# Nine of the modulation's eighteen column pairs summed on VectorE in place of TensorE

## The chip, the cores and the metric

One core of one Trainium2 chip runs the whole program. The metric is the device time of one execution in microseconds (us); the kernel before took 1485.22 us, the median of 3 runs (1482.81 to 1487.04). Names: PE is TensorE, DVE is VectorE, ACT is ScalarE, POOL is GpSimd, SP is SyncE, whose queue issues the weight loads.

## What is computed

Two transformer blocks, one after the other, on x of 256 tokens by 1024 columns. The first block is steered by a vector c of 1024 numbers: nine vectors of 1024 columns (shift, scale and gate for three sub-layers) come from one product with a 1024 x 9216 matrix, `w_ada`.

```
mod = silu(c) @ w_ada + b_ada                       # 9 vectors of 1024
sh1, sc1, g1, sh2, sc2, g2, sh3, sc3, g3 = split(mod, 9)
u = rmsnorm(h) * (1 + sc1) + sh1
h = h + 0.5 * g1 * swiglu(u)                        # up 1024 x 5632, down 2816 x 1024  ("f1")
u = rmsnorm(h) * (1 + sc2) + sh2
h = h + g2 * hybrid_mixer(u)
u = rmsnorm(h) * (1 + sc3) + sh3
h = h + 0.5 * g3 * swiglu(u)                        # the same shapes again  ("f2")
```

After it come attention, an MLP, an mLSTM, another MLP and a last norm. The change touches only the product that makes `mod`, in f1 and f2.

## The kernel before, in words

**Weights.** All weights stream through four SBUF slots of 1 MB (`raw0` to `raw3`). SP issues the loads in one fixed order, the list `plan.loads`, one load to a slot in turn, so load n can be issued only when load n-4 has been used up; the queue waits in order, so a load also waits for all loads listed ahead of it (L557 to L578). A slab is 8 blocks of 128 rows by 256 columns. It is split into a high part `w_hi` (ACT, L1250) and a low part `w_lo` (first half of the slab by DVE in `ahead`, L1825; second half by POOL, L621), and then its slot is free. PE multiplies each block with the high and the low part of the activations (L669 and L671). `ahead(n)` splits slab n+1; ACT and DVE call it at the place of slab n in their own programs.

**The modulation.** `w_ada` is worked off in 18 pairs p of 512 columns. Each pair is two loads of 1 MB, halves a = 0 and 1, of four 128-row blocks each. `ada_sums(p)` on PE (L639) multiplies each block with a 32-column operand whose one used column is silu(c); four blocks go to four 32-row strips of a PSUM bank. `row_out(p)` on ACT (L1273) copies the bank to an SBUF row tile `arow`. `mod_sums(p)` on PE (L648) takes `arow` as the stationary operand and a column of ones, which sums over the partitions and turns the row to a column. `mod_out(p)` on DVE (L1834) adds the bias.

**f1, ups.** For i in 0 to 10 there are two slabs, (i, 0) and (i, 1). On DVE each i is: `ahead`, `mid_low` (L1945, from i = 1), `total` (L1904, which empties the PSUM banks), `ahead`, `total`, then the product `mt` (L1956). On PE, after i = 1, 3, 5, 7, 9 come `ada_sums` of pairs 4 to 8 and one i later their `mod_sums`. The two loads of a pair stand in the list behind the slab after their i (`due`).

**f1, downs.** For g in 0 to 3 there are three slabs (g, 0), (g, 1), (g, 2), the last with 6 blocks, and no totals, only one residual per g (`residual`, L1925) and a `square`. `ada_sums` of pairs 9 to 12 follow g = 0 to 3 on PE; their two loads stand behind slab (g+1, 0) in the list. So the list reads: (0,0) (0,1) (0,2) (1,0) 9a 9b (1,1) (1,2) (2,0) 10a 10b (2,1) (2,2) (3,0) 11a 11b (3,1) (3,2), the mixer's first slab, 12a 12b. `mod_sums` of 9, 10, 11 follow g = 1, 2, 3; pair 12 ends the stage, then `squares` (L709), on which the norm ahead of the mixer waits.

**f2** has the same loops with one pair, 17, after i = 1. Pairs 0 to 3 are worked ahead of f1, pairs 13 to 16 in and after the mixer.

Of the kernel before, what the change touches and what calls it, by code (L numbers as in the profile page):

```python
# [132 lines left out]
class Plan:  # L133
# [39 lines left out]
        self.shared[key] = [(b, n) for b, n in uses.items() if n > self.seen[b]]  # L173
        self.seen.update(self.shared[key])

    def ada(self, p, late=True):
        both = [("ada", 2 * p), ("ada", 2 * p + 1)]
        if late:
            self.due += both
        else:  # L180
            self.loads += both
        self.group("ada", p)

    def bank(self, *key):
        return self.sums[key]
# [2 lines left out]
def make_plan(A):  # L188
    plan = Plan()
# [14 lines left out]
    def ffn(name, up, down):  # L204
        ups, downs, mods = ADA[name]
        for i in range(11):
            for t in range(2):
                plan.weight((name, i, t), up, 0, 8, i * SLAB + t * FF)
                plan.group(name, i, t)
            if i in ups:  # L210
                plan.ada(ups[i])
            if i - 1 in ups:
                plan.group("mod", ups[i - 1])
        for g in range(4):
            for q in range(3):
                plan.weight((name + "d", g, q), down, 8 * q, min(8, KF - 8 * q), g * SLAB)
            plan.group(name + "d", g)
            if g in downs:
                plan.ada(downs[g])
            if g in mods:  # L220
                plan.group("mod", mods[g])
        if 4 in mods:
            plan.group("mod", mods[4])
# [42 lines left out]
    for kind, j in MSLABS:  # L266
# [4 lines left out]
    return plan  # L271


ADA = {"f1": ({1: 4, 3: 5, 5: 6, 7: 7, 9: 8}, {0: 9, 1: 10, 2: 11, 3: 12}, {1: 9, 2: 10, 3: 11, 4: 12}),
       "f2": ({1: 17}, {}, {})}
MSLABS = ([("mqk", 0), ("mqk", 2), ("mvo", 0), ("mqk", 1), ("mvo", 1), ("mqk", 3)]
          + [("mvo", j) for j in range(2, 8)])
MSILU = (0, 2, 1, 3)
# [36 lines left out]
def build(nc, A, out):  # L315
# [11 lines left out]
    with ctx:  # L327
# [228 lines left out]
        def _(sp):  # L556
            def load(i):  # L557
                kind, n = plan.loads[i]
                r = i % SLOTS
                if i >= SLOTS:  # L560
                    before, m = plan.loads[i - SLOTS]
                    if before == "ada":
                        sp.wait_ge(s("ada_sums"), 2 * turn(m // 2) + m % 2 + 1)
                    else:
                        for h in range(2):
                            sem, count = low_ready(m, h)
                            sp.wait_ge(sem, count)
                if kind == "ada":
                    w = A["w_ada"][0].rearrange("(k p) n -> p k n", p=P)
                    p, a = divmod(n, 2)  # L570
                    sp.dma_start(raw4[r], w[:, 4 * a:4 * a + 4, p * 512:(p + 1) * 512]).then_inc(raw_loaded[r], 16)
                    return
                w, k0, nk, col, wide = plan.slabs[n]
                w = w.rearrange("(k p) n -> p k n", p=P)
                if wide:
                    sp.dma_start(raw4[r], w[:, k0:k0 + 4, col:col + 2 * SLAB]).then_inc(raw_loaded[r], 16)
                else:
                    sp.dma_start(raw[r][:, 0:nk, :], w[:, k0:k0 + nk, col:col + SLAB]).then_inc(raw_loaded[r], 16)  # L578
# [46 lines left out]
        def _(pe):  # L625
# [15 lines left out]
                    mm.then_inc(s("ada_sums"), 1)  # L641

            def mod_sums(p):
                b, before = plan.bank("ada", p)
                pe.wait_ge(bank_free[b], before + 1)
                b = open_bank("mod", p)
                for q in range(4):
                    mm = pe.matmul(bank(b)[:, q:q + 1], row_at(p)[:, q * P:(q + 1) * P], cs("ones")[:, 0:1],  # L648
                                   start=True, stop=True, skip_group_check=True)
                mm.then_inc(s("mod_sums"), 1)  # L650
# [65 lines left out]
            def ffn(name, norm, then):  # L716
                ups, downs, mods = ADA[name]
                ready = u_ready(norm)
                for i in range(11):
                    for t in range(2):  # L720
                        slab((name, i, t), (name, i, t), U, ready=ready if i == 0 else None)
                    if i in ups:
                        ada_sums(ups[i])
                    if i - 1 in ups:
                        mod_sums(ups[i - 1])
                for g in range(4):
                    for q in range(3):
                        slab((name + "d", g, q), (name + "d", g), MIDS, q, 3, (s("mid_ready"), MID[name], 2))
                    if g in mods:
                        mod_sums(mods[g])  # L730
                    if g in downs:
                        ada_sums(downs[g])
                if then not in LATE:
                    squares(then)
                if 4 in mods:
                    mod_sums(mods[4])
# [500 lines left out]
        def _(act):  # L1237
# [29 lines left out]

            def row_out(p):
                b, before = plan.bank("ada", p)
                act.wait_ge(s("ada_sums"), 2 * turn(p) + 2)  # L1270
                if turn(p) >= 2:
                    act.wait_ge(s("mod_sums"), turn(p) - 1)
                act.copy(row_at(p), bank(b)).then_inc(bank_free[b], 1)  # L1273
# [42 lines left out]
            def ffn(name, norm_name, then):  # L1316
# [9 lines left out]
                for i in range(11):  # L1326
# [6 lines left out]
                    ba, before_a = plan.bank(*a)  # L1333
                    act.wait_ge(bank_free[ba], before_a + 1)
                    act.activation(sil, mt2, ACT.Silu).then_inc(s("sil_ready"), 1)
                    if i - 1 in ups:
                        row_out(ups[i - 1])
                    low_out(b)
                mid(10)
                table(ACT.Sqrt)  # L1340
                for g in range(4):
                    for q in range(3):
                        ahead(plan.slab[(name + "d", g, q)])
                        if q == 0 and g - 1 in downs:
                            row_out(downs[g - 1])
                        if q == 1 and g and then in LATE:
                            fresh(then, (name + "d", g - 1), g - 1)
                if 3 in downs:
# [461 lines left out]
        def _(dve):  # L1810
# [20 lines left out]
            def mod_out(p):  # L1831
# [3 lines left out]
                    .then_inc(bank_free[b], 1)  # L1835
                dve.wait_ge(bank_free[b], before + 1)

            def square(c):
                sl = slice(2 * c, 2 * c + 2)
                dve.tensor_tensor(uf[:, sl, :], hT[:, sl, :], hT[:, sl, :], mul).then_inc(s("sq_ready"), 1)  # L1840
# [92 lines left out]
            def ffn(name, norm_name, gate, then):  # L1933
# [12 lines left out]
                        .then_inc(s("mid_ready"), 1)  # L1946
                for i in range(11):
                    a, b = (name, i, 0), (name, i, 1)
                    ahead(plan.slab[a])
                    if i:  # L1950
                        mid_low(i - 1)
                    total(a, mt2)
                    ahead(plan.slab[b])
                    total(b, sil2)
                    dve.wait_ge(s("sil_ready"), {"f1": 0, "f2": 11}[name] + i + 1)
                    dve.tensor_tensor(mt, sil, sil2, mul).then_inc(s("mid_f"), 1)  # L1956
                    if i - 1 in ups:
                        mod_out(ups[i - 1])
                mid_low(10)
                link(dve.tensor_scalar(gcol[:, KD:2 * KD], mod_at(gate), 0.5, None, mul))  # L1960
                for g in range(4):
                    for q in range(3):
                        ahead(plan.slab[(name + "d", g, q)])
                        if q == 1 and g - 1 in mods:
                            mod_out(mods[g - 1])
                        if q == 1 and g and then in LATE:
# [749 lines left out]
```

## Time and profile before

| | |
|---|---|
| median of 3 runs | 1485.22 us |
| the profiled execution, its own time | 1483.01 us |
| its span in the profile | 1481.2 us |
| f1, first matmul of the ups to the norm ahead of the mixer | 41.2 to 255.3 us |
| mean granted clock of PE | 0.981 |

The span is the time from the first to the last instruction; the own time has some 1.8 us around it. An engine's busy time says how long it had an instruction in work, not whether anything waited for it; that is read from the waits, and from the spacing of instructions that recur (a residual ends each down group, so the starts of two residuals are one group apart). A timeline row gives start, length, engine, line, operation, the count of merged instructions, and in brackets how long the engine had been idle and what ended that.

### The profile page before, as it was taken

The numbers are of one execution on the slowest core, as the hardware profiler recorded it, in microseconds if no ns is written. First come the engines' busy times: TensorE is split into PE (matmuls) and PEld (weight loads), VectorE is DVE, ScalarE is ACT, GpSimd is POOL, SyncE is SP. The second block draws the span as 40 slices with busy tenths as digits, with TensorE's granted clock in tenths as the row PEclk, the third lists the DMA queues.
The fourth block names the chain that finished last, engine by engine and source line by source line (L and its number), as shares of the span: only waits on it lengthen the run. The fifth ranks groups of instructions, "written<-read, shape, count | busy, mean of one in ns | idle before, by whom it ended". The sixth has DMA issues, their size and how long they took to land.

```text
span 1481.2 us, 28403 instructions
## 1 busy us (share of the span) xinstructions
PE 1396.5 (94%) x11871; PEld 1252.0 (85%) x11871; DVE 855.4 (58%) x1300; ACT 714.9 (48%) x1149; POOL 700.5 (47%) x805
## 2 busy tenths in 40 slices
PE   6999999888998998999999899879999999999998
PEld 2788877788987887978888789778899999888998
DVE  3544444686977347664544577657643585676533
ACT  1554533674444333445555546535544466555442
POOL 0555453333233223545666443336665543566653
PEclk8999999999999999999999999979999999999999
DMA  9777777553334442457555644325655544455551
GB/s 331 248 258 253 252 255 279 89 169 115 115 118 147 132 150 90 162 188 240 176 192 185 206 132 147 120 86 171 198 181 192 174 139 143 145 182 186 199 184 44
DMA packets 234445, 258.19 MB, mean 174 GB/s; under 512 B 8457, under 2 KB 211663, under 8 KB 234319
## 3 DMA queue, kind: packets, MB, share of 16 engines
q1 hardware_dynamic: 230272, 252.35, 51.8%
q10 hardware_dynamic: 4047, 4.04, 1.4%
q8 instruction: 94, 1.54, 0.4%
q14 instruction: 32, 0.26, 0.1%
HBM read 253.75 MB, written 2.62 MB: 173 GB/s over the span
## 4 chain that ended last, share of the span: by engine, by line
PE 82%; DVE 11%; ACT 4%; issue 2%; DMA 1%; POOL 0%; DVEq 0%; SPq 0%; ACTq 0%
PE ps L675 34%; PE ps L669 24%; PE ps L671 12%; PE ps L916 2%; PE ps L639 2%; DVE w_lo L1825 2%; ACT w_hi L1250 1%; PE ps L709 1%; PE ps L648 1%; PE ps L960 1%; DVE mt L2047 1%; DMA raw<-in_w_ada 1%; DVE sil L2047 1%; DVE u_hl L1882 1%; PE ps L983 0%
## 5 line engine op out<-in xcount | busy, mean ns | idle before, releaser
L621 POOL TENSOR_TENSOR w_lo<-raw,w_hi 128x256 fp32r<-128x256 f32 x800 | 699.9, 905 | 763.6 <-ACT w_hi L1250 763.6
L1250 ACT CAST w_hi<-raw 128x1024 fp32r<-128x1024 f32 (+1 forms) x408 | 411.2, 1044 | 169.0 <-PE ps L675 106.3
L669 PE MATMUL ps<-u_hl,w_hi 128*128 128x512 f32 x1216 | 431.4, 399 | 9.8 <-issue 8.1
L675 PE MATMUL ps<-u_hl,w_hi 128*128 128x256 f32 x1856 | 353.3, 291 | 11.8 <-POOL w_lo L621 3.8
L1825 DVE TENSOR_TENSOR w_lo<-raw,w_hi 128x1024 fp32r<-128x1024 f32 x204 | 267.9, 1313 | 141.2 <-ACT w_hi L1250 140.4
L671 PE MATMUL ps<-u_hl,w_lo 128*128 128x256 f32 x1216 | 340.7, 280 | 0.0
L675 PEld LDWEIGHTS ps<-u_hl,w_hi 128*128 128x128 f32 x1856 | 292.8, 194 | 27.3 <-issue 10.7
L669 PEld LDWEIGHTS ps<-u_hl,w_hi 128*128 128x128 f32 x1216 | 229.2, 188 | 72.1 <-issue 16.4
L675 PE MATMUL ps<-u_hl,w_lo 128*128 128x256 f32 x928 | 264.7, 285 | 1.3 <-issue 1.3
L671 PEld LDWEIGHTS ps<-u_hl,w_lo 128*128 128x128 f32 x1216 | 230.4, 190 | 0.3 <-issue 0.2
L675 PE MATMUL ps<-mid_hl,w_hi 128*128 128x256 f32 x1024 | 182.6, 282 | 0.0
L675 PEld LDWEIGHTS ps<-u_hl,w_lo 128*128 128x128 f32 x928 | 180.1, 194 | 0.0
L675 PEld LDWEIGHTS ps<-mid_hl,w_hi 128*128 128x128 f32 x1024 | 157.1, 188 | 0.1
L1265 ACT COPY lowp<-ps 128x256 f32<-128x256 f32 x152 | 49.2, 376 | 209.6 <-PE ps L671 209.6
L675 PE MATMUL ps<-mid_hl,w_lo 128*128 128x256 f32 x512 | 144.1, 281 | 0.0
L669 PE MATMUL ps<-mid_hl,w_hi 128*128 128x512 f32 x352 | 124.4, 395 | 1.3 <-DVE w_lo L1825 1.3
L1904 DVE TENSOR_TENSOR sil<-ps,lowp 128x256 f32<-128x256 f32 x108 | 40.8, 419 | 132.9 <-ACT lowp L1265 132.9
L671 PE MATMUL ps<-mid_hl,w_lo 128*128 128x256 f32 x352 | 99.5, 283 | 0.0
L675 PEld LDWEIGHTS ps<-mid_hl,w_lo 128*128 128x128 f32 x512 | 96.4, 188 | 0.0
L669 PEld LDWEIGHTS ps<-mid_hl,w_hi 128*128 128x128 f32 x352 | 66.1, 188 | 19.4 <-issue 2.5
L671 PEld LDWEIGHTS ps<-mid_hl,w_lo 128*128 128x128 f32 x352 | 66.2, 188 | 0.0
L639 PE MATMUL ps<-raw,cpad 128*32 128x512 f32 x288 | 38.8, 655 | 10.7 <-ACT cpad L1380 9.5
(368 smaller groups left out, 1536.5 us busy)
## 6 DMA issues: line engine op xcount, KB each, us to landing
raw<-in_mlp_w SPq DMA_DIRECT2D x64, 1024.0 KB, 5.2
raw<-in_w_ffn_up SPq DMA_DIRECT2D x44, 1024.0 KB, 5.1
raw<-in_w_ada SPq DMA_DIRECT2D x36, 1024.0 KB, 7.2
raw<-in_w_in SPq DMA_DIRECT2D x30, 1024.0 KB, 5.2
raw<-in_w_ffn_down SPq DMA_DIRECT2D x16, 1024.0 KB, 5.6
raw<-in_attn_w_in SPq DMA_DIRECT2D x12, 1024.0 KB, 4.9
raw<-in_mlstm_w_in SPq DMA_DIRECT2D x12, 1024.0 KB, 5.1
raw<-in_w_ffn_down SPq DMA_DIRECT2D x8, 768.0 KB, 4.6
```

Of the source, the lines that this page charges most:

```text
L621: pool.tensor_tensor(w_lo[half][:, kt, :], src[:, kt, :], w_hi[half][:, kt, :].bitcast(F32), ALU.subtract).then_inc(low_ready(n, h)[0], 1)
L639: mm = pe.matmul(bank(b)[32 * k:32 * k + 32, :], cpad[:, 4 * a + k, :], raw4[r][:, k, :], start=(a == 0), stop=(a == 1), skip_group_check= ...
L648: mm = pe.matmul(bank(b)[:, q:q + 1], row_at(p)[:, q * P:(q + 1) * P], cs("ones")[:, 0:1], start=True, stop=True, skip_group_check=True)
L669: pe.matmul(two(b - 10 + m), x, z, start=(first and kt == ks.start), stop=False, skip_group_check=True)
L671: mm = pe.matmul(o[:, 0:S], y, z[:, 0, :], start=False, stop=(last and kt == ks.stop - 1), skip_group_check=True)
L675: mm = pe.matmul(bank(b)[:, m * S:(m + 1) * S], a, z[c] if type(z) is tuple else z[:, c, :], start=(first and m == 0 and kt == ks.start an ...
L916: mm = pe.matmul(bank(b + j)[into(rows, n), o:o + CH], left[x, n, h, :], right(x, n, h), start=True, stop=True)
L1250: act.copy(w_hi[t % HALVES][:, 0:k, :], src).then_inc(hi_ready, 1)
L1265: op = act.copy(lowp[b != 10][:, m, :], two(b - 10 + m)[:, 1, :])
L1825: dve.tensor_tensor(w_lo[half][:, 0:k, :], src, w_hi[half][:, 0:k, :].bitcast(F32), sub)\
L1904: op = dve.tensor_tensor(dst[:, m, :], two(b - 10 + m)[:, 0, :], lowp[b != 10][:, m, :], add)
L2047: op = dve.scalar_tensor_tensor(y, x, w, y, mul, add)
```

## The change

Pairs 4 to 11 and 17 (`BY_VECTOR`) leave `ada_sums` and `row_out`. In their place a generator `rows(p, a)` on DVE makes the row as eight sums of products per pair, four per half: each takes one 128 x 512 block straight from the slot, times silu(c) of its partition, plus the row so far (the first is a product alone). Every step but the last of a half waits for its own end before DVE goes on (`link`). Steps are taken one at a time between DVE's other instructions: four per i in the ups, and in the down groups 1 to 3 three, three and two after the `ahead` of the three slabs. A slot with a half of `w_ada` is free when DVE has done its fourth step. In the ups the two halves of a pair are listed one slab apart, in i and i+1, and start one i earlier; `mod_sums` and `mod_out` come two i behind the first half. In the downs the order of the loads is as before. Pair 12 and the rest stay on PE. `row_sums` takes the place of `ada_sums` and `bank_free` in the waits of SP and PE.

```
--- before.py
+++ after.py
@@ -173,13 +173,14 @@
-    def ada(self, p, late=True):
-        both = [("ada", 2 * p), ("ada", 2 * p + 1)]
+    def ada(self, p, late=True, halves=(0, 1)):
+        parts = [("ada", 2 * p + a) for a in halves]
         if late:
-            self.due += both
+            self.due += parts
         else:
-            self.loads += both
-        self.group("ada", p)
+            self.loads += parts
+        if p not in BY_VECTOR:
+            self.group("ada", p)
@@ -208,9 +209,11 @@
             if i in ups:
-                plan.ada(ups[i])
+                plan.ada(ups[i], halves=(0,))
             if i - 1 in ups:
-                plan.group("mod", ups[i - 1])
+                plan.ada(ups[i - 1], halves=(1,))
+            if i - 2 in ups:
+                plan.group("mod", ups[i - 2])
@@ -271,8 +274,10 @@
-ADA = {"f1": ({1: 4, 3: 5, 5: 6, 7: 7, 9: 8}, {0: 9, 1: 10, 2: 11, 3: 12}, {1: 9, 2: 10, 3: 11, 4: 12}),
+ADA = {"f1": ({0: 4, 2: 5, 4: 6, 6: 7, 8: 8}, {0: 9, 1: 10, 2: 11, 3: 12}, {1: 9, 2: 10, 3: 11, 4: 12}),
        "f2": ({1: 17}, {}, {})}
+BY_VECTOR = (4, 5, 6, 7, 8, 9, 10, 11, 17)
+BY_TENSOR = (2, 3, 0, 1, 12, 13, 14, 15, 16)
@@ -560,7 +565,11 @@
                     if before == "ada":
-                        sp.wait_ge(s("ada_sums"), 2 * turn(m // 2) + m % 2 + 1)
+                        p, a = divmod(m, 2)
+                        if p in BY_VECTOR:
+                            sp.wait_ge(s("row_sums"), 2 * BY_VECTOR.index(p) + a + 1)
+                        else:
+                            sp.wait_ge(s("ada_sums"), 2 * BY_TENSOR.index(p) + a + 1)
@@ -641,8 +650,11 @@
             def mod_sums(p):
-                b, before = plan.bank("ada", p)
-                pe.wait_ge(bank_free[b], before + 1)
+                if p in BY_VECTOR:
+                    pe.wait_ge(s("row_sums"), 2 * BY_VECTOR.index(p) + 2)
+                else:
+                    b, before = plan.bank("ada", p)
+                    pe.wait_ge(bank_free[b], before + 1)
@@ -719,16 +731,14 @@
-                    if i in ups:
-                        ada_sums(ups[i])
-                    if i - 1 in ups:
-                        mod_sums(ups[i - 1])
+                    if i - 2 in ups:
+                        mod_sums(ups[i - 2])
                 for g in range(4):
                     for q in range(3):
                         slab((name + "d", g, q), (name + "d", g), MIDS, q, 3, (s("mid_ready"), MID[name], 2))
                     if g in mods:
                         mod_sums(mods[g])
-                    if g in downs:
+                    if g == 3 and g in downs:
                         ada_sums(downs[g])
@@ -1333,16 +1343,12 @@
-                    if i - 1 in ups:
-                        row_out(ups[i - 1])
...
-                        if q == 0 and g - 1 in downs:
-                            row_out(downs[g - 1])
@@ -1835,6 +1841,30 @@
+            def rows(p, a):
+                done = 2 * BY_VECTOR.index(p) + a
+                r = arrived(dve, ("ada", 2 * p + a))
+                if a == 0:
+                    dve.wait_ge(s("mod_sums"), turn(p) - 1)
+                else:
+                    dve.wait_ge(s("row_sums"), done)
+                row = row_at(p)
+                for k in range(4):
+                    x, c = raw4[r][:, k, :], cpad[:, 4 * a + k, 0:1]
+                    op = (dve.scalar_tensor_tensor(row, x, c, row, mul, add) if a or k else
+                          dve.tensor_scalar(row, x, c, None, mul))
+                    if k < 3:
+                        link(op)
+                        yield
+                op.then_inc(s("row_sums"), 1)
+                yield
+
+            def both_rows(p):
+                yield from rows(p, 0)
+                yield from rows(p, 1)
@@ -1946,21 +1976,29 @@
                     a, b = (name, i, 0), (name, i, 1)
+                    row = rows(ups[i - 1], 1) if i - 1 in ups else rows(ups[i], 0) if i in ups else iter(())
                     ahead(plan.slab[a])
                     if i:
                         mid_low(i - 1)
                     total(a, mt2)
+                    next(row, None)
                     ahead(plan.slab[b])
+                    next(row, None)
                     total(b, sil2)
+                    next(row, None)
                     dve.wait_ge(s("sil_ready"), {"f1": 0, "f2": 11}[name] + i + 1)
                     dve.tensor_tensor(mt, sil, sil2, mul).then_inc(s("mid_f"), 1)
-                    if i - 1 in ups:
-                        mod_out(ups[i - 1])
+                    next(row, None)
+                    if i - 2 in ups:
+                        mod_out(ups[i - 2])
...
                 for g in range(4):
+                    row = both_rows(downs[g - 1]) if g and g - 1 in downs else iter(())
                     for q in range(3):
                         ahead(plan.slab[(name + "d", g, q)])
+                        for _ in range((3, 3, 2)[q]):
+                            next(row, None)
                         if q == 1 and g - 1 in mods:
                             mod_out(mods[g - 1])
```

## Rows read from the trace of the kernel before

**Rows 1.** The page, parts 1, 4 and 5 (busy, ns | idle before).
```profile
PE 1396.5 (94%) x11871; PEld 1252.0 (85%) x11871; DVE 855.4 (58%) x1300; ACT 714.9 (48%) x1149; POOL 700.5 (47%) x805
...
PE 82%; DVE 11%; ACT 4%; issue 2%; DMA 1%; POOL 0%; DVEq 0%; SPq 0%; ACTq 0%
...
L1265 ACT COPY lowp<-ps 128x256 f32<-128x256 f32 x152 | 49.2, 376 | 209.6 <-PE ps L671 209.6
```

**Rows 2.** Waits of PE, 41 to 250 us (total us, times, longest).
```profile
PE ps L669 <- DVE u_hl L1882: 0.3, 1, 0.3
```

**Rows 3.** Timeline of DVE, up slabs of f1 (start us, us).
```profile
65.87 0.76 DVE L1904 TENSOR_TENSOR sil<-ps,lowp 128x256 f32<-128x256 f32 x2 [3.41 <-ACT lowp L1265]
...
73.58 0.76 DVE L1904 TENSOR_TENSOR mt<-ps,lowp 128x256 f32<-128x256 f32 x2 [3.94 <-ACT lowp L1265]
...
79.22 0.76 DVE L1904 TENSOR_TENSOR sil<-ps,lowp 128x256 f32<-128x256 f32 x2 [3.41 <-ACT lowp L1265]
...
91.21 0.76 DVE L1904 TENSOR_TENSOR sil<-ps,lowp 128x256 f32<-128x256 f32 x2 [3.31 <-ACT lowp L1265]
```

**Rows 4.** Timeline of PE, same stretch: one pair of w_ada.
```profile
65.09 1.92 PE L639 MATMUL ps<-raw,cpad 128*32 128x512 f32 x16
```

**Rows 5.** By line (ns min/median/max); the last three of 185-260 us.
```profile
L1956 DVE TENSOR_TENSOR mt<-sil,sil x22: 691/693/694, 55.4 to 778.7; 128x512 f32<-128x512 f32 x22
...
L1945 DVE TENSOR_TENSOR mid_hl<-mt,mid_hl x22: 692/1226/1232, 57.1 to 780.1; 128x512 fp32r<-128x512 f32 x22
...
L621 POOL TENSOR_TENSOR w_lo<-raw,w_hi x40: 730/738/1797, 186.2 to 249.7; 128x256 fp32r<-128x256 f32 x40
L1250 ACT CAST w_hi<-raw x24: 619/1047/1053, 184.2 to 246.5; 128x1024 fp32r<-128x1024 f32 x20, 128x512 fp32r<-128x512 f32 x4
L1825 DVE TENSOR_TENSOR w_lo<-raw,w_hi x12: 1225/1226/1774, 185.3 to 244.9; 128x1024 fp32r<-128x1024 f32 x12
```

**Rows 6.** Timeline of DVE, down groups of f1: residuals, one square.
```profile
196.71 1.79 DVE L1925 SCALAR_TENSOR_TENSOR hT<-ps,gcol,hT 128x256 f32<-128x256 f32 x4 [4.67 <-PE ps L671]
198.53 0.69 DVE L1840 TENSOR_TENSOR uf<-hT 128x512 f32<-128x512 f32 x1
...
214.20 1.79 DVE L1925 SCALAR_TENSOR_TENSOR hT<-ps,gcol,hT 128x256 f32<-128x256 f32 x4 [4.66 <-PE ps L671]
...
250.73 1.79 DVE L1925 SCALAR_TENSOR_TENSOR hT<-ps,gcol,hT 128x256 f32<-128x256 f32 x4 [4.00 <-PE ps L671]
```

**Rows 7.** Timeline of SP's queue, down groups: loads issued.
```profile
198.58 5.17 SPq L571 DMA_DIRECT2D raw<-in_w_ada  x2
206.58 9.79 SPq L578 DMA_DIRECT2D raw<-in_w_ffn_down  x3
```

**Rows 8.** DMA issues (median us to landing); a window of back-to-back loads.
```profile
raw<-in_w_ffn_up SPq DMA_DIRECT2D x44, 1024.0 KB, 5.1
...
raw<-in_w_ffn_down SPq DMA_DIRECT2D x16, 1024.0 KB, 5.6
...
204.00:210.00 6.00, 6.00 (x35) 5.24 (x35) 1.62 (x2) 1.68 (x3) 1.43 (x2) 1.00 1.04 395
```

**Rows 9.** Timelines of PE and ACT, end of f1.
```profile
251.41 1.92 PE L639 MATMUL ps<-raw,cpad 128*32 128x512 f32 x16
253.26 1.99 PE L709 MATMUL ps<-uf,cst 128*128 128x256 f32 x8
...
255.30 0.47 ACT L1282 ACTIVATE rms<-ps,cc 128x256 f32<-128x256 f32 x1 [1.31 <-PE ps L709]
```

**Rows 10.** Near the start: timeline of PE; window (PEclk third from last).
```profile
33.25 3.24 PE L639 MATMUL ps<-raw,cpad 128*32 128x512 f32 x16
...
34.00:36.00 2.00, 2.00 (x16) 0.39 (x8) 0.00 (x0) 0.00 (x0) 0.00 (x0) 0.51 1.07 375
```

**Rows 11.** Timeline of DVE, ups of f2, around pair 17.
```profile
674.92 0.76 DVE L1904 TENSOR_TENSOR sil<-ps,lowp 128x256 f32<-128x256 f32 x2 [3.42 <-ACT lowp L1265]
...
682.62 0.76 DVE L1904 TENSOR_TENSOR mt<-ps,lowp 128x256 f32<-128x256 f32 x2 [3.94 <-ACT lowp L1265]
```

More of the change, by code:

```diff
@@ L1269, in row_out @@
                 b, before = plan.bank("ada", p)
-                act.wait_ge(s("ada_sums"), 2 * turn(p) + 2)
+                act.wait_ge(s("ada_sums"), 2 * BY_TENSOR.index(p) + 2)
                 if turn(p) >= 2:
```

## The prediction, made before the result was known

> **What bounds the kernel now.** I read the page first: PE is busy 94% of the span and carries 82% of the chain that ended last, while DVE is busy 58% [rows 1]. That says that a microsecond taken from PE is worth up to a microsecond, and that DVE has room on average. An average hides stages, so I read the stage next. In f1, from 41 to 250 us, PE waits for nothing: its longest wait is 0.3 us [rows 2]. So there PE's own time is the bound, and `ada_sums` is part of it: the totals that follow slabs (1,1) and (2,0) start 7.71 us apart with a pair between them and the next two 5.64 us apart without [rows 3], so a pair costs PE 2.07 us, as its 16 matmuls show [rows 4]. Last I read the weight queue, since the change also alters who frees a slot. In the down groups each residual comes some 18 us after the last (17.49, then 36.53 for two) [rows 6], and the queue issues pair 10 at 198.58 us, right after PE has worked off pair 9 at the end of group 0, and the next down slabs only at 206.58 us [rows 7]. So there the four slots, not the transfer rate, set when a load starts.
>
> **The change part by part.** All sums stand against the profiled execution's own time, 1483.0 us; the median of the runs shown is 2.2 us above it.
>
> *Removed from PE:* nine `ada_sums` of 2.07 us: five in f1's ups, three in its downs, one in f2. The nine `row_out` on ACT go too; I cost them at nothing, since ACT stands idle for PE ahead of its copies of the banks, 209.6 us in all [rows 1]; without that cover each would be worth about a copy of twice 376 ns.
>
> *Added to DVE:* 72 instructions of 128 x 512. The nearest rows are a product of two SBUF tiles of that size, 0.69 us, and the subtraction `mid_low` of the same size, 0.69 us at best but 1.23 us as a rule, because POOL is subtracting then [rows 5]. So one step costs between 0.69 and 1.23 us; I take 0.69 where POOL idles and 1.23 where it works.
>
> *Ups of f1.* Per pair of i the period is now 25.34 us [rows 3]. After PE ends slab (i,1), DVE runs total 1.5 us (with ACT's copy ahead of it), step 0.69, `mt` 0.69, step 1.23, split 1.77: 5.8 us, and PE wants that split after 5.64. Each i without a `mod_sums` loses some 0.25 us; in the others the turning covers it (25.34 - 2.07 - 4 x 5.64 = 0.7 us). The loads fit: a half of `w_ada` is issued when the slab ahead of it is split, one slab (5.64 us) before DVE wants it, and lands in 5.1 us [rows 8]; what it is late by delays the split queued behind it on DVE, and eats DVE's slack, up to some 2 us, before PE feels it. The turnings and `mod_out` that come one i later cost nothing, since the columns are first read after i = 10. Five pairs give 5 x (2.07 - 0.25) = 9.1 us. *f2:* 7.70 us between the totals around pair 17 [rows 11], 2.06 more than without; gain 1.8 us.
>
> *Downs of f1.* Here SP's order matters. Slabs (g+1,1) and (g+1,2) are listed behind both halves of the next pair, and those need the slots of the pair before. Load 10a needs 9b's slot, and everything behind 10a in the queue waits with it. DVE frees 9b with its last two steps, which stand behind the `ahead` that splits slab (2,0); and (2,0) itself needs 9a's slot. So one group has a chain of its own. Zero is PE's end of group 0 (196.6 us):
> - residual and square to 2.6 [rows 6]; split of (1,1) 1.23, to 3.8; three steps 0.69 + 2 x 1.23, to 7.0; split of (1,2) under POOL 1.77, to 8.8; fourth step, to 9.5: 9a's slot is free;
> - (2,0) is issued, lands after 5.1 [rows 8], to 14.6; cast on ACT 1.05 and split 1.23 [rows 5], to 16.8; two steps of 1.23, to 19.3: 9b's slot is free. PE, without `ada_sums`, ended group 1 at 17.5 - 2.07 = 15.4 and waits in `mod_sums` until 19.3.
> - From there 10a, 10b and (2,1) land one behind the other. 1 MB at 395 GB/s [rows 8] is 2.65 us, so 5.1 + 2 x 2.65 = 10.4, to 29.7; cast and split, to 32.0, while PE, after 0.7 and 5.64, had ended (2,0) at 25.6; three steps 3.15, split 1.77, step 0.69, to 37.6; (3,0) lands, cast, split, two steps: 5.1 + 1.05 + 1.23 + 2.46, to 47.5: 10b's slot is free. The chain takes 28.2 us a group; PE has 36.53 / 2 - 2.07 = 16.2 us of work in it.
> - The same for group 3, to 75.7. Then pair 12, which PE still sums, can only now be issued: two loads 7.75, the last half on PE 1.0, `squares` 2.0, to 86.4.
>
> Before, `squares` ended at 255.3 us [rows 9], 58.7 after zero, with pair 12 hidden behind the last residual. So the downs lose 27.7 us. What is late next is the norm ahead of the mixer, which nothing covers, so the loss stays in the time.
>
> *The clock.* PE's waits of 4 to 7 us may be followed by the lower clock: near the start, at a granted clock of 0.51 (1.2 GHz), a pair took 3.24 us in place of 1.92 [rows 10, 4]. In groups 2 and 3 PE has slack for it. At the end, pair 12 and `squares` could take 0 to 2.6 us more; I take 1.3, the middle, as no row shows such a wait here.
>
> Sum: -9.1 - 1.8 + 27.7 + 1.3 = +18.1, or 1501.1 us; on the median, 1503.3 us.
>
> *A rule weighed.* The rows show 0.54 us more for a DVE subtraction while POOL subtracts [rows 5]. By the Trainium skill, "SBUF — State Buffer", section "Who interferes with whom", a DVE instruction with two SBUF inputs and a GpSimd instruction that reads SBUF hold the shared port in turn, for a whole instruction each. By that rule a step could wait out a whole POOL subtraction, 0.74 us by the median here, so 1.43 us, and with four such steps in a group's chain the sum would, as an estimate, be 2.4 us higher. The trace agrees that the two wait for each other, and its 1.23 decides the size.
>
> **The rivals.**
> *The slots come free in time (faster).* DVE's sums in the downs run far enough ahead that no load waits for them; then only PE's time counts: -9.1 - 1.8 - 3 x 2.07 = -17, or 1468. For it: PE waits for nothing now, and DVE idles 4 to 5 us before each residual [rows 2, 6]. Against: it decides by whether 9b's slot is free some 15 us before PE wants (2,1), at 15.4 + 0.7 + 5.6 = 21.7 in the count above, so by 7; DVE has done two or three of eight steps by then. 6%.
> *The chain is short (within 0.3%).* All steps cost 0.69, all splits 1.23, and loads land in 4.5 us: the chain falls by some 4 us a group, the loss to 15.7, the gains of ups and f2 stay whole at 12.4, and the sum is +3.3: 1488.5. For it: all these lengths occur [rows 5], a landing of 4.5 nearly [rows 8]. Against: POOL subtracts just when a slab has landed, as DVE's steps then do. 6%.
> *DVE becomes the bound in the ups (much slower).* If steps and POOL's subtractions wait for each other throughout, each i is late by 1 to 1.5 us, eleven times, and the ups' gain turns to a loss of 5: 1517. For it: DVE's work in an i (two totals 1.5, four steps 3.8, two splits 3.0, `mt` 0.7, `mid_low` 1.2) would be 10.2 of 11.3 us. Against: two of the four steps fall where POOL idles. 9%.
>
> **How the numbers follow.** The forecast has 79%. Within it, all steps at 0.69 and no clock loss give some 9 us less, 1494; 1.23 throughout, landings of 5.6 us and the full clock loss some 8 us more, 1511. The range of 1491 to 1512 holds these and part of the outer cases. 0.3% is 4.5 us, about what a measurement of this kernel can tell from no change. Faster 0.06, same 0.06, slower 0.88: the first two rivals, and the rest.
>
> **What would show it.** In the changed profile, the ups' period per pair falls from 25.3 to about 23.5 us; the residuals of the four groups stand about 19, 28 and 28 us apart; PE waits 5 to 7 us for `w_lo` of (2,1) and (3,1) and 4 to 6 us for `arow` ahead of three `mod_sums`; ACT's cast waits 8 us or more for DMA at these slabs; SP waits for DVE's sums; the norm's square root, at 255.3 before, is some 20 us late. I am wrong if the residuals stay 16 us apart, or if PE waits in the ups.

## The result, and the profile after

The changed kernel takes 1506.38 us, median of 4 runs (1505.49 to 1507.65), against 1485.49 us before (4 runs, 1482.81 to 1487.04): a ratio of 1.0148, with a 95% interval of 1.0129 to 1.0166 (the quotient of the two medians is 1.0141). By the medians it is 20.9 us slower; 18.1 was forecast, and the time lies in the range. The profiled execution has 1505.49 us of its own, in a span of 1503.7 us.

Cut at events that both traces have, the two profiled executions differ as follows (us; "total" is the first total of a block, "norm" the square root that follows f1):

| stretch | before | after | difference |
|---|---|---|---|
| start to f1's first total | 48.91 | 49.12 | +0.2 |
| f1: first total to first residual | 147.80 | 140.91 | -6.9 |
| f1: first residual to norm | 58.59 | 90.23 | +31.6 |
| norm to f2's first total | 401.80 | 401.57 | -0.2 |
| f2: first total to first residual | 136.93 | 136.21 | -0.7 |
| the rest of the span | 687.17 | 685.66 | -1.5 |

So the ups give, the downs of f1 take more than four times as much, and the stretches behind the norm are together only 2.4 us shorter, so most of the loss stays.

The page of the changed kernel, parts 1 and 4:

```profile
PE 1391.6 (93%) x11727; PEld 1255.5 (83%) x11727; DVE 932.6 (62%) x1372; ACT 710.9 (47%) x1140; POOL 737.2 (49%) x805
...
PE 72%; DVE 15%; ACT 5%; DMA 4%; issue 3%; POOL 1%; SPq 0%; DVEq 0%; ACTq 0%
```

Beside [rows 1]: DVE's work grew by 77 us, yet it is busy only 62% of the span. The chain that ended last tells more than the shares: PE's part fell from 82% to 72%, DVE's rose from 11% to 15%, and DMA's from 1% to 4%. So DVE's new steps stand on the path, and loads stand there beside them.

PE's waits in the changed kernel (us in all, times, longest), first from 41 to 190 us, the ups of f1, then from 190 to 290 us, its downs:

```profile
PE ps L681 <- DVE w_lo L1831: 3.1, 7, 0.5
```
```profile
PE ps L660 <- DVE arow L1856: 12.6, 3, 4.3
PE ps L681 <- DVE w_lo L1831: 7.0, 2, 3.5
PE ps L648 <- DMA raw<-in_w_ada: 4.7, 2, 4.0
```

Before, up to 250 us, the longest wait was 0.3 [rows 2]. Now PE waits 24.3 us in the downs, at the places that were named: ahead of the three `mod_sums`, for the slabs behind a pair, and for the loads of pair 12. Who is late behind whom is seen in the timeline of DVE in group 2 and the residuals around it:

```profile
190.03 1.79 DVE L1955 SCALAR_TENSOR_TENSOR hT<-ps,gcol,hT 128x256 f32<-128x256 f32 x4 [4.66 <-PE ps L683]
...
207.36 2.34 DVE L1856 SCALAR_TENSOR_TENSOR arow<-raw,cpad,arow 128x512 f32<-128x512 f32 x2
209.62 1.77 DVE L1955 SCALAR_TENSOR_TENSOR hT<-ps,gcol,hT 128x256 f32<-128x256 f32 x4
...
222.36 1.23 DVE L1831 TENSOR_TENSOR w_lo<-raw,w_hi 128x1024 fp32r<-128x1024 f32 x1 [10.24 <-ACT w_hi L1260]
...
228.35 3.15 DVE L1856 SCALAR_TENSOR_TENSOR arow<-raw,cpad,arow 128x512 f32<-128x512 f32 x3
...
235.68 1.23 DVE L1831 TENSOR_TENSOR w_lo<-raw,w_hi 128x1024 fp32r<-128x1024 f32 x1 [3.99 <-ACT w_hi L1260]
236.82 2.34 DVE L1856 SCALAR_TENSOR_TENSOR arow<-raw,cpad,arow 128x512 f32<-128x512 f32 x2
239.09 1.21 DVE L1877 TENSOR_TENSOR uf<-uf 128x512 f32<-128x512 f32 x1
240.34 1.79 DVE L1955 SCALAR_TENSOR_TENSOR hT<-ps,gcol,hT 128x256 f32<-128x256 f32 x4
...
268.85 1.77 DVE L1955 SCALAR_TENSOR_TENSOR hT<-ps,gcol,hT 128x256 f32<-128x256 f32 x4
```

the loads that SP's queue issues in the same stretch (x2 are the halves of one pair, the line's duration reaches over waits inside its group):

```profile
209.73 0.92 SPq L580 DMA_DIRECT2D raw<-in_w_ada  x2
210.74 19.22 SPq L587 DMA_DIRECT2D raw<-in_w_ffn_down  x3
239.19 0.92 SPq L580 DMA_DIRECT2D raw<-in_w_ada  x2
```

and the timeline of ACT, the cast that ends the longest idle time, and the norm:

```profile
221.28 3.60 ACT L1260 CAST w_hi<-raw 128x1024 fp32r<-128x1024 f32 x4 [14.22 <-DMA raw<-in_w_ffn_down]
...
280.26 0.47 ACT L1292 ACTIVATE rms<-ps,cc 128x256 f32<-128x256 f32 x1 [2.11 <-PE ps L721]
```

Read them as one chain. DVE's last two steps on pair 9 end at 209.7; that frees a slot, and within 0.1 us the queue issues pair 10 and, behind it, slab (2,1). That slab has landed at 221.28, DVE has idled 10.24 us for its cast, and now come split, three steps, split, three steps. The fourth step, done near 229.4, frees the slot for (3,0), whose cast lets the split at 235.68 begin; behind that one stand the last two steps, and at 239.19 the queue goes on. From slot to slot this takes 29.5 us, and half of it (10.24 and 3.99) is DVE idle for a load that itself waited for DVE. The chain that ended last takes the same way: in this stretch it goes through `arow`, SP's queue, the loads, the casts and the splits, and through none of PE's work. Two of its pieces are these loads, slabs (2,1) and (3,1) (start us, us):

```profile
210.74 10.52 DMA raw<-in_w_ffn_down
...
240.21 9.51 DMA raw<-in_w_ffn_down
```

### The profile page after: what moved, and what is told of

Its sections match the earlier page's. It is cut to its first block, busy times and chain, and to the rows that moved or that the text cites. A ratio compares the mean times of both kernels' runs of the same rounds, so it can differ in the third digit from the quotient of the medians.

```text
span 1503.7 us, 28196 instructions
## 1 busy us (share of the span) xinstructions
PE 1391.6 (93%) x11727; PEld 1255.5 (83%) x11727; DVE 932.6 (62%) x1372; ACT 710.9 (47%) x1140; POOL 737.2 (49%) x805
## 4 chain that ended last, share of the span: by engine, by line
PE 72%; DVE 15%; ACT 5%; DMA 4%; issue 3%; POOL 1%; SPq 0%; DVEq 0%; ACTq 0%
PE ps L687 33%; PE ps L681 19%; PE ps L683 10%; DVE w_lo L1831 3%; DMA raw<-in_w_ffn_down 2%; PE ps L926 2%; DVE arow L1856 2%; ACT w_hi L1260 2%; DMA raw<-in_w_ada 1%; PE ps L648 1%; PE ps L721 1%; PE ps L970 1%; DVE mt L2085 1%; POOL w_lo L630 1%; PE ps L660 1%
## 5 line engine op out<-in xcount | busy, mean ns | idle before, releaser
L630 POOL TENSOR_TENSOR w_lo<-raw,w_hi 128x256 fp32r<-128x256 f32 x800 | 736.7, 951 | 749.3 <-ACT w_hi L1260 749.3
L1831 DVE TENSOR_TENSOR w_lo<-raw,w_hi 128x1024 fp32r<-128x1024 f32 x204 | 276.3, 1355 | 150.1 <-ACT w_hi L1260 148.8
L687 PEld LDWEIGHTS ps<-mid_hl,w_hi 128*128 128x128 f32 x1024 | 157.1, 188 | 0.1
L687 PE MATMUL ps<-mid_hl,w_lo 128*128 128x256 f32 x512 | 144.1, 281 | 0.0
L681 PE MATMUL ps<-mid_hl,w_hi 128*128 128x512 f32 x352 | 131.8, 413 | 8.3 <-DVE w_lo L1831 8.3
L683 PE MATMUL ps<-mid_hl,w_lo 128*128 128x256 f32 x352 | 102.6, 291 | 0.0
L687 PEld LDWEIGHTS ps<-mid_hl,w_lo 128*128 128x128 f32 x512 | 96.4, 188 | 0.0
L681 PEld LDWEIGHTS ps<-mid_hl,w_hi 128*128 128x128 f32 x352 | 69.9, 199 | 25.8 <-DVE w_lo L1831 9.5
L683 PEld LDWEIGHTS ps<-mid_hl,w_lo 128*128 128x128 f32 x352 | 70.0, 199 | 0.0
L1856 DVE SCALAR_TENSOR_TENSOR arow<-raw,cpad,arow 128x512 f32<-128x512 f32 x63 | 65.6, 1041 | 1.9 <-DVE mt L1934 0.6
```

What stands on the lines that cost most here:

```text
L630: pool.tensor_tensor(w_lo[half][:, kt, :], src[:, kt, :], w_hi[half][:, kt, :].bitcast(F32), ALU.subtract).then_inc(low_ready(n, h)[0], 1)
L681: pe.matmul(two(b - 10 + m), x, z, start=(first and kt == ks.start), stop=False, skip_group_check=True)
L683: mm = pe.matmul(o[:, 0:S], y, z[:, 0, :], start=False, stop=(last and kt == ks.stop - 1), skip_group_check=True)
L687: mm = pe.matmul(bank(b)[:, m * S:(m + 1) * S], a, z[c] if type(z) is tuple else z[:, c, :], start=(first and m == 0 and kt == ks.start an ...
L1831: dve.tensor_tensor(w_lo[half][:, 0:k, :], src, w_hi[half][:, 0:k, :].bitcast(F32), sub)\
L1856: op = (dve.scalar_tensor_tensor(row, x, c, row, mul, add) if a or k else dve.tensor_scalar(row, x, c, None, mul))
```

## The experiments

The difference of two kernels is taken below in the stretches of the table, since the start scatters: f1's first total stands between 45.24 and 50.99 us in the eight traces, and both ends come from kernels whose programs are the same up to there.

**The ups alone.** Pairs 9 to 11 go back to TensorE, pairs 4 to 8 and 17 stay on VectorE.

```
-BY_VECTOR = (4, 5, 6, 7, 8, 9, 10, 11, 17)
+BY_VECTOR = (4, 5, 6, 7, 8, 17)
...
@@ PE, downs
-                    if g == 3 and g in downs:
+                    if g in downs and downs[g] not in BY_VECTOR:
                         ada_sums(downs[g])
@@ ACT, downs
+                        if q == 0 and g - 1 in downs and downs[g - 1] not in BY_VECTOR:
+                            row_out(downs[g - 1])
@@ DVE, downs
-                    row = both_rows(downs[g - 1]) if g and g - 1 in downs else iter(())
+                    row = both_rows(downs[g - 1]) if g and downs.get(g - 1) in BY_VECTOR else iter(())
```

> Pairs 9, 10 and 11 go back to PE, with row_out on ACT; pairs 4 to 8 and 17 stay on DVE. Theory (the slots): the ups and f2 gain, the downs return to what they were; in the changed kernel the first residual of the downs came 6.7 us earlier than before, and f2 gives some 2 us, so 1485.5 - 6.7 - 2 = 1477, residuals of the downs 17.5, 18.3 and 18.2 us apart. Rival (DVE's extra work and its sharing with POOL cost time wherever it stands): the ups show it too, and at least half of the gain is missing: 1481 or more.

Measured: 1476.51 us (4 runs, 1471.37 to 1478.63) against 1484.28, ratio 0.9928 (0.9902 to 0.9954). First total to first residual takes 141.05 us, as in the changed kernel; first residual to norm 58.64, as before. PE's waits from 41 to 190 us, in this kernel:

```profile
PE ps L681 <- DVE w_lo L1833: 3.0, 7, 0.5
```

So the ups' part of the change is a gain of some 7.8 us. Six of the seven waits, of 0.5 us each, belong to it; the seventh, of 0.2 us at the first slab of the downs, stood there before.

**The downs alone.** Pairs 9 to 11 on VectorE; the lines of the ups and their row of `ADA` are those of before the change.

```
-BY_VECTOR = (4, 5, 6, 7, 8, 9, 10, 11, 17)
+BY_VECTOR = (9, 10, 11)
...
```

> Only pairs 9, 10 and 11 are summed on DVE, with the steps three, three and two; all others are on PE as before. Theory (the slots): the whole loss without the gain: the norm's square root came 25 us late in the changed kernel after ups that were 6.7 us early, so about 31 to 32 us: 1516 to 1518, residuals 19.6, 30 and 28.5 us apart. Rival (the downs suffer because the ups, now shorter, leave the loads less time): the downs alone lose less than 20 us, 1505 or below.

Measured: 1515.57 us (4 runs, 1513.28 to 1517.23), ratio 1.0202 (1.0183 to 1.0221): 31.3 us slower. First total to first residual 147.46, first residual to norm 87.56. PE's waits from 190 to 290 us, in this kernel:

```profile
PE ps L658 <- DVE arow L1860: 13.9, 3, 5.4
PE ps L679 <- DVE w_lo L1835: 5.7, 2, 3.0
PE ps L646 <- DMA raw<-in_w_ada: 3.8, 2, 3.2
```

The waits of the changed kernel stand here without the ups' work, so the downs need no help from the ups to lose. In the stretch from first residual to norm they lose 29.0 us here, against 31.6 in the changed kernel; about half of the difference is slab (2,1), which could be cast 10.31 us after pair 10 was issued, in place of 11.55. By the medians the two parts add up to +23.5, against +20.9 for both together. In this trace the stretch from the norm to f2's first total, whose program is unchanged, takes 408.2 us in place of 401.6 to 404.4 in the other seven; no run here shows why.

**The last two steps ahead of the split.** The eight steps of a pair stand 4, 4, 0 behind the three `ahead` of a group, in place of 3, 3, 2. So the fourth step goes ahead of the split of the next slab, and the last two ahead of the split after it. No instruction is added or taken away, and the order of the loads is the same.

```
-                        for _ in range((3, 3, 2)[q]):
+                        for _ in range((4, 4, 0)[q]):
```

> The changed kernel with DVE's steps in a down group taken four, four and none, in place of three, three and two: the same 72 instructions, but both slots of a pair are free before DVE waits for the slab that was loaded into the first of them. Theory (a slot freed behind a wait for a load): the chain of a group loses one landing, cast and split, and the residuals come 19 to 22 us apart in place of 28 to 31: 20 us off, 1483 to 1487. Rival (the DVE work in the downs and its sharing with POOL is what costs): the same work at nearly the same places, so 1502 or more.

Measured: 1487.89 us (10 runs, 1486.05 to 1493.54), ratio 1.0027 (1.0011 to 1.0043). Of the loss of 20.9 us, 3.6 are left. The residuals stand 16.4, 24.8 and 22.1 us apart (19.6, 30.7 and 28.5 in the changed kernel; the expected 19 to 22 us missed the first two), and first residual to norm takes 72.64. DVE's timeline ahead of the second residual, in this kernel:

```profile
198.40 3.58 DVE L1856 SCALAR_TENSOR_TENSOR arow<-raw,cpad,arow 128x512 f32<-128x512 f32 x4
202.81 1.22 DVE L1831 TENSOR_TENSOR w_lo<-raw,w_hi 128x1024 fp32r<-128x1024 f32 x1 [0.82 <-ACT w_hi L1260]
```

and the longest of PE's waits from 190 to 290 us:

```profile
PE ps L681 <- DVE w_lo L1831: 8.9, 2, 6.0
```

The eighth step ends at 201.98, 14.4 us after the first residual, and the queue issues pair 10 at 202.01; in the changed kernel that was 19.7 us after it. The wait for `arow` is gone. So three steps of a pair, taken earlier, are worth 17 us of the whole kernel, and mostly the last two, which took DVE 2.3 us and stood behind a split that waits for a load. The fourth step has a small part: the cast of slab (2,0), whose slot it frees, begins 14.2 us after the first residual in place of 15.0, which is 0.9 of the 5.2 us by which pair 10 is issued earlier. What is left is the other half of the chain: slab (2,1) still stands behind both halves of pair 10.

**The loads behind the slabs.** The halves of pairs 9 to 11 are listed behind slabs (g,1) and (g,2) of the group in which VectorE sums them, so that no slab stands in the queue behind a load that waits for VectorE's last steps. The steps are 3, 3, 2 again.

```
                 plan.weight((name + "d", g, q), down, 8 * q, min(8, KF - 8 * q), g * SLAB)
+                if q < 2 and downs.get(g - 1) in BY_VECTOR:
+                    plan.ada(downs[g - 1], halves=(q,))
             plan.group(name + "d", g)
-            if g in downs:
+            if g in downs and downs[g] not in BY_VECTOR:
                 plan.ada(downs[g])
```

> The changed kernel with the steps as they are, three, three and two, but the two halves of pairs 9, 10 and 11 are listed one place each later among the down slabs: behind slabs (g,1) and (g,2), so that no slab that PE wants soon stands behind them in SP's order. Theory (slots and the order of the queue): PE's work alone sets the downs, residuals 15.5 to 16.5 us apart, pair 12 is loaded in time: 1485.5 - 6.7 - 2 - 3 x 2.07 = 1470 to 1472. Rival (the DVE work in the downs costs): 1502 or more; if only the sharing with POOL costs, some 3 us a group, 1480.

Measured: 1470.47 us (4 runs, 1469.55 to 1473.94), ratio 0.9903 (0.9884 to 0.9923): 14 us faster than before and some 35 faster than the change, with the same 72 steps on DVE. The residuals, in this kernel:

```profile
190.76 1.79 DVE L1957 SCALAR_TENSOR_TENSOR hT<-ps,gcol,hT 128x256 f32<-128x256 f32 x4 [4.66 <-PE ps L685]
...
206.20 1.79 DVE L1957 SCALAR_TENSOR_TENSOR hT<-ps,gcol,hT 128x256 f32<-128x256 f32 x4 [0.30 <-PE ps L685]
...
222.67 1.79 DVE L1957 SCALAR_TENSOR_TENSOR hT<-ps,gcol,hT 128x256 f32<-128x256 f32 x4 [0.24 <-PE ps L685]
```

and the waits of SP's queue for DVE's sums from 41 to 290 us, first in this kernel and then in the changed one:

```profile
SPq L589 <- DVE arow L1858: 46.4, 15, 4.4
SPq L582 <- DVE arow L1858: 4.3, 1, 4.3
```
```profile
SPq L587 <- DVE arow L1856: 66.4, 13, 15.8
SPq L580 <- DVE arow L1856: 27.8, 3, 9.4
```

The queue still waits for DVE's sums, but never over 4.4 us, where it had been 15.8, and PE has no wait in the downs that it did not have before. The residuals follow each other by 15.4, 16.5 and 16.3 us: PE's own work of 16.2 us in a group, as the prediction counted it. So in the downs VectorE's work itself, and its sharing with GpSimd, costs PE nothing in this order. The order of the loads does.

**TensorE kept at work in the last two waits.** The changed kernel, with matmuls of constants ahead of the last `mod_sums` and of the last `ada_sums`; nobody reads what they give.

```
+                    if g == 3 and g in mods:
+                        warm(4)
                     if g in mods:
                         mod_sums(mods[g])
                     if g == 3 and g in downs:
+                        warm(4)
                         ada_sums(downs[g])
```

> The changed kernel with four matmuls of 512 columns on constants, into a bank nobody reads, in PE's two last waits of the downs: ahead of the last mod_sums and ahead of ada_sums of pair 12. In the changed kernel these waits were 4.3 and 4.0 us, the granted clock was 0.50 to 0.74 until the norm, and the square root came 11.4 us after the last residual, against 4.6 before. Theory (the waits let the clock fall, and that costs up to the 2.6 us of the prediction): the clock stays at 1.00 in this stretch and the square root comes 2 to 2.6 us earlier, 9 us after the last residual. Rival (pair 12's landing sets the end, whatever the clock): 11 us or more after it. The total moves by less than the scatter either way: 1502 to 1507.

Measured, in one run: 1499.25 us, of which 3.1 are the start (first total at 45.98). So I read the tail alone: last residual to norm takes 9.66 us in place of 11.41. The tail on PE in the changed kernel, and two windows of it (us, PE, PEld, DVE, ACT, POOL busy, granted clock, DMA, GB/s):

```profile
267.85 1.05 PE L660 MATMUL ps<-cst,arow 128*128 128x1 f32 x8 [4.27 <-DVE arow L1856]
272.95 1.93 PE L648 MATMUL ps<-raw,cpad 128*32 128x512 f32 x8 [4.05 <-DMA raw<-in_w_ada]
275.56 1.94 PE L648 MATMUL ps<-raw,cpad 128*32 128x512 f32 x8 [0.68 <-DMA raw<-in_w_ada]
277.43 2.79 PE L721 MATMUL ps<-uf,cst 128*128 128x256 f32 x8
```
```profile
264.00:268.00 4.00, 0.15 (x2) 0.15 (x2) 3.66 (x4) 1.15 (x2) 2.77 (x3) 1.00 0.00 0
...
272.00:276.00 4.00, 2.37 (x12) 0.40 (x16) 0.00 (x0) 0.00 (x0) 0.00 (x0) 0.50 1.06 400
```

and the same in this kernel:

```profile
270.21 1.06 PE L648 MATMUL ps<-raw,cpad 128*32 128x512 f32 x8 [0.50 <-DMA raw<-in_w_ada]
272.75 1.06 PE L648 MATMUL ps<-raw,cpad 128*32 128x512 f32 x8 [1.48 <-DMA raw<-in_w_ada]
273.75 1.99 PE L721 MATMUL ps<-uf,cst 128*128 128x256 f32 x8
```
```profile
272.00:276.00 4.00, 3.25 (x21) 2.20 (x21) 0.00 (x0) 0.80 (x2) 0.00 (x0) 1.00 1.08 385
```

After two waits of over 4 us PE works at 0.50, that is 1.2 GHz: a half of `w_ada` takes 1.93 us in place of 1.06, the squares 2.79 in place of 1.99. With matmuls in the waits the windows from 255 to 280 us read 1.00, but for 0.5 to 1.5 us PE still waits for each half. The last half comes 6.6 us after the last residual here (272.75 less 266.12) and 6.7 in the changed kernel (275.56 less 268.85), so the loads of pair 12 bound the tail in both, and in these two single traces the clock is worth 1.75 us in it.

**A step moved in the ups, on top of the loads behind the slabs.** The fourth step of an i stands behind the next split in place of ahead of it.

```
+                last = iter(())
                 for i in range(11):
...
                     ahead(plan.slab[a])
+                    next(last, None)
...
                     dve.tensor_tensor(mt, sil, sil2, mul).then_inc(s("mid_f"), 1)
-                    next(row, None)
+                    last = row
```

> The version with the loads listed behind, and in the ups DVE's fourth step moved behind the next split, where it delays mid_low in place of the split. Theory (the 0.5 us that PE lost in each i without a mod_sums is the step ahead of the split, 1.23 us while POOL subtracts): no wait of PE for w_lo is left in the ups, the stretch from f1's first total to its first residual falls from 141 to 138 us and f2 gives another 1 us, so 1470.5 - 4 = 1466.5. Rival (DVE and POOL are full, and a step that moves only moves the wait): 141 us as before, 1470.

Measured: 1465.93 us (4 runs, 1462.58 to 1470.52) against 1486.4, ratio 0.987 (0.9838 to 0.9903), the fastest of all. DVE after a total of the ups, first in the changed kernel and then in this one:

```profile
66.55 0.76 DVE L1934 TENSOR_TENSOR sil<-ps,lowp 128x256 f32<-128x256 f32 x2 [1.30 <-ACT lowp L1275]
67.34 0.75 DVE L1856 SCALAR_TENSOR_TENSOR arow<-raw,cpad,arow 128x512 f32<-128x512 f32 x1
68.13 0.69 DVE L1990 TENSOR_TENSOR mt<-sil,sil 128x512 f32<-128x512 f32 x1
68.74 1.23 DVE L1856 SCALAR_TENSOR_TENSOR arow<-raw,cpad,arow 128x512 f32<-128x512 f32 x1
69.89 1.76 DVE L1831 TENSOR_TENSOR w_lo<-raw,w_hi 128x1024 fp32r<-128x1024 f32 x1
```
```profile
62.27 0.76 DVE L1936 TENSOR_TENSOR sil<-ps,lowp 128x256 f32<-128x256 f32 x2 [0.78 <-ACT lowp L1277]
63.06 0.75 DVE L1858 SCALAR_TENSOR_TENSOR arow<-raw,cpad,arow 128x512 f32<-128x512 f32 x1
63.85 0.69 DVE L1994 TENSOR_TENSOR mt<-sil,sil 128x512 f32<-128x512 f32 x1
64.46 1.76 DVE L1833 TENSOR_TENSOR w_lo<-raw,w_hi 128x1024 fp32r<-128x1024 f32 x1
66.14 1.22 DVE L1858 SCALAR_TENSOR_TENSOR arow<-raw,cpad,arow 128x512 f32<-128x512 f32 x1
```

and PE's waits from 41 to 180 us, in this kernel:

```profile
PE ps L683 <- DVE w_lo L1833: 0.2, 1, 0.2
```

The split ends 5.10 us after its total began in the one, 3.95 in the other, and the six waits of 0.5 us are gone; the one that is left stood there before the change. First total to first residual takes 136.7 us against 141.2 with the loads alone moved, which is more than the 2.9 us of the waits, and no row here shows where the rest comes from; f2's stretch from its first total takes 134.4 against 136.2. The downs lose 1.3 us of this again (first residual to norm 53.99 against 52.74).

## Why the prediction was right, and where its terms were off

**What bounds the kernel, and the chain of the downs.** This held: PE was bound by its own time, and a slot that is freed late holds up all that is listed behind it. The strongest sign is that the same 72 instructions cost 20.9 us in the order of the change, 3.6 us with three steps of each pair moved, and gain 14 us with the loads listed elsewhere. The places were right too: the waits for `arow` are 4.3 us at most (4 to 6 foretold), SP waits for DVE's sums, ACT's casts wait 8.8 to 14.2 us for loads (8 or more foretold), the norm comes 25 us later (20 foretold). The waits for `w_lo` are 3.5 us, not 5 to 7: PE runs at a granted clock of 0.50 from 209 to 217 us, behind its wait for `arow`, and so reaches the slab later. That takes nothing from the chain.

**The step that failed by its size: the downs.** From the first residual, the sum had the queue go on with the next pair at 19.3, 28.2 us later, and 28.2 later again, and the norm 10.7 us behind that and 1.3 for the clock. The trace has 19.7 (209.73 less 190.03), 29.5, 28.6 and 12.4 (280.26 less 267.82): 31.6 us more than before, where 29.0 was forecast. Nearly half of what is missing is one row: slab (2,1) could be cast 11.55 us after pair 10 was issued (209.73 to 221.28), where 10.4 was taken from a landing of 5.1 and two transfers of 2.65. For (3,1) it was 10.56 (239.19 to 249.75). The sum counted three transfers there, but the slab listed behind, (2,2) or (3,2), is in flight with them. What DMA moved from the issue to the cast, for (2,1) and then for (3,1):

```profile
DMA packets 2743, 3.82 MB, mean 331 GB/s; under 512 B 48, under 2 KB 1718, under 8 KB 2742
...
DMA packets 2402, 3.46 MB, mean 328 GB/s; under 512 B 48, under 2 KB 1378, under 8 KB 2402
```

Three loads of 1 MB are 3.15 MB, and 0.36 MB more at some 390 GB/s is 0.9 of the 1 us between the two. The run with steps 4, 4, 0 shows the same (11.57 us and 3.84 MB, 10.36 and 3.40), and so does the run of the downs alone, where both come early (10.31 and 3.38, 10.38 and 3.40). Why more of the slab behind goes first in some of these cases stays open. Another part is the pair's fourth step, counted at 0.69: in group 2 it took 1.16 us on the chain, from 228.42 to 229.58. The residuals of the list, foretold 28 us apart, stand 30.7 apart in group 2, 1.3 us of it from this longer chain and 1.2 because I left out that DVE adds two squares (L1877, 1.21 us) between the last two steps and the residual. That addition is not in the chain, as the queue goes on ahead of its end (239.19), so it costs the time nothing.

**The clock.** The term of 1.3 us measured 1.75, in the run that took it away, which is the tail's 0.4 us above its 12.0. It was in the sum for the right reason: a wait, then half the clock, at the one place where PE has no slack.

**The ups.** The steps cost what the rows gave, 0.75 us alone and 1.23 while POOL subtracts, and the first of a pair, which only multiplies, 0.49 and 0.96. What was off is "each i without a `mod_sums` loses some 0.25 us": the change brings six waits of 0.49 us, one in each i without a `mod_sums` up to i = 9 and so one more than the five that the sum took, and the gain over five pairs is 6.9 us in place of 9.1. Gain and waits together, 9.8 us, are nearly five times the 2.07 of a pair. The terms of the estimate add up to 5.88 us, not 5.8, which is 0.24 behind PE's need of 5.64, so a small error in that chain doubled the loss. I had also said that I would be wrong if PE waits in the ups: it does, by 2.9 us more than before, and the last experiment shows which step makes it wait. That sign was too strict, as the sum itself had some loss there. In **f2** the gain is 0.7 and not 1.8; two new waits of 0.4 us make most of the difference, and they go with the same edit.

**The rule weighed.** By the Trainium skill, "SBUF — State Buffer", section "Who interferes with whom", a VectorE instruction with two SBUF inputs and a GpSimd instruction that reads SBUF hold the shared port in turn, for a whole instruction, which by the rule could have made a step 1.43 us. Here the trace has 1.23 and 0.75: POOL's work adds 0.48 us to a step, less than POOL's median subtraction of 0.74 [rows 5]. That the two disturb each other is shown on both sides, for POOL's mean subtraction grew from 905 to 951 ns over its 800; the size of the rule is not what these rows show.

**The rivals.** "The slots come free in time" and "the chain is short" fell with the change as it is. But the former's price was near: where the loads are put so that they do come in time, the kernel gains 14 us, and with the step moved 20.5 us, against 17 worked out. "DVE becomes the bound in the ups" fell with the run of the ups alone, which gains.

Not tried was a kernel in which GpSimd's subtractions are taken away or moved, so what the sharing costs in the ups is read from the durations alone.

## What to carry to other kernels

When work moves to a later engine, ask first when it lets go of its buffers, and what is listed behind the load that wants them: with one queue in order, a slot freed late holds up loads that have nothing to do with it. Follow the circle (load, cast, split, step, slot, load) once around and compare its length with the bound engine's work in the same stretch; where it is longer, neither the engine's average nor the price of the moved operations tells the time. Put the last reader of a buffer ahead of any wait for another load, or list the load behind what can be fetched without it.

## What the runs showed of the hardware

- f1's first total falls between 45.24 and 50.99 us in eight executions, and both of these ends have the same program ahead of them. That is most of what whole runs scatter (1481.11 to 1488.95 us over 13 runs of the kernel before). f1's ups, behind it, repeat within 0.4 us (140.91 and 141.05, 147.80 and 147.46), but the stretch from the norm to f2's first total takes 401.6 to 408.2 us with the same program in all eight, so the start is not the only place that scatters.
- PE's granted clock was 0.50 (1.2 GHz) from 209 to 217 us, behind a wait of 4.33 us, and from 272 to 276 us, behind waits of 4.27 and 4.05 us with 1.05 us of work between them. It was 1.00 (2.4 GHz) at the second of these places where matmuls of constants stood in the waits.
- A product of 128x512 with a column (L1857) took 0.49 us alone, the same with an addition 0.75; beside POOL's subtractions 0.96 and 1.23. What POOL adds is 0.47 to 0.48 us to either. In the ups, from 50 to 180 us, each step that POOL was busy through took 1.22 to 1.24 us, and each of the others 0.75, or 0.49 for a product alone.
- Four loads issued close together are not served strictly one behind the other: the third was complete when 3.38 to 3.84 MB had moved, where three loads are 3.15, so some of the fourth went with them.
